# Neighbourhood attention with the meta keys spread by fours beside each row of keys: one score matmul of 176 columns, key parts of 88 rows

**Trace summary.** The page is one execution under the profiler, slowest core; times in us unless marked ns, Lnnn a source line. Parts: engine busy times, 40 slices in busy tenths (PEclk is TensorE's granted clock), DMA queues, the critical chain, the costliest instruction groups (busy, mean ns, idle before and its releaser), DMA issues.

```text
span 2455.3 us, 54078 instructions
## 1 busy us (share of the span) xinstructions
PE 2428.7 (99%) x18936; PEld 2334.8 (95%) x18936; DVE 1774.9 (72%) x3125; ACT 1164.0 (47%) x1695; POOL 587.2 (24%) x434
## 2 busy tenths in 40 slices
PE   8999999999999999999999999999999999999998
PEld 8999899999999888889999999999999999999987
DVE  6877877777777655678888878888872566666665
ACT  5444444444444444447665633333544444444443
POOL 0400000000000000004432357777777211111100
PEclk9999999999999999999999999999999999999999
DMA  8544655555555666676555545555555544455444
GB/s 277 202 161 137 207 178 183 189 177 187 186 185 190 202 183 185 184 223 193 166 173 173 176 159 171 172 176 190 172 171 172 183 159 158 159 167 160 154 160 138
DMA packets 152258, 438.25 MB, mean 178 GB/s; under 512 B 32307, under 2 KB 47068, under 8 KB 152044
## 3 DMA queue, kind: packets, MB, share of 16 engines
q1 hardware_dynamic: 148988, 424.97, 53.3%
q0 software_dynamic: 3184, 12.14, 1.8%
HBM read 434.88 MB, written 11.09 MB: 182 GB/s over the span
## 4 chain that ended last, share of the span: by engine, by line
PE 82%; DVE 8%; issue 4%; ACT 3%; DVEq 1%; DMA 1%; ACTq 0%; SPq 0%
PE bank L1099 20%; PE bank L1101 20%; PE bank L1100 20%; PE bank L1094 11%; PE bank L1095 6%; DVE wlo L1554 3%; ACT whi L623 2%; PE bank L1331 1%; PE bank L1458 1%; ACT cv L796 1%; ACT cg L796 1%; PE bank L1436 1%; PE bank L1302 1%; DVE cg L1869 1%; DVE cv L1872 1%
## 5 line engine op out<-in xcount | busy, mean ns | idle before, releaser
L1099 PE MATMUL bank<-xhl,whi 128*128 128x256 f32 (+1 forms) x4492 | 1289.9, 287 | 4.0 <-DVE wlo L1554 3.8
L1101 PE MATMUL bank<-xhl,wlo 128*128 128x256 f32 (+1 forms) x4492 | 1281.2, 285 | 0.0
L1100 PE MATMUL bank<-xhl,whi 128*128 128x256 f32 (+1 forms) x4492 | 1278.1, 285 | 0.0
L623 ACT CAST whi<-raw 128x1024 fp32r<-128x1024 f32 x784 | 810.3, 1045 | 572.6 <-PE bank L1101 428.1
L1554 DVE TENSOR_TENSOR wlo<-raw,whi 128x1024 fp32r<-128x1024 f32 x624 | 766.7, 1239 | 259.8 <-ACT whi L623 255.5
L1099 PEld LDWEIGHTS bank<-xhl,whi 128*128 128x128 f32 x4492 | 848.4, 189 | 7.9 <-DVE wlo L1554 4.0
L1101 PEld LDWEIGHTS bank<-xhl,wlo 128*128 128x128 f32 x4492 | 848.9, 189 | 0.0
L1100 PEld LDWEIGHTS bank<-xhl,whi 128*128 128x128 f32 x4492 | 847.2, 189 | 0.8 <-issue 0.2
L564 POOL TENSOR_TENSOR wlo<-raw,whi 128x1024 fp32r<-128x1024 f32 x160 | 383.9, 2407 | 126.7 <-ACT whi L623 126.7
L1094 PE MATMUL bank<-fhl,whi 128*128 128x512 f32 x928 | 330.0, 399 | 1.3 <-DVE wlo L1554 1.3
L1095 PE MATMUL bank<-fhl,wlo 128*128 128x256 f32 x960 | 264.6, 281 | 0.0
(11 more groups left out here) (289 smaller groups left out, 2527.1 us busy)
## 6 DMA issues: line engine op xcount, KB each, us to landing
raw<-w_up SPq DMA_DIRECT2D x176, 512.0 KB, 3.9
raw<-w_na SPq DMA_DIRECT2D x128, 512.0 KB, 3.6
raw<-w_ssm SPq DMA_DIRECT2D x96, 512.0 KB, 3.8
raw<-w_glu SPq DMA_DIRECT2D x96, 512.0 KB, 3.5
raw<-w_down SPq DMA_DIRECT2D x80, 512.0 KB, 3.8
raw<-w_qkv SPq DMA_DIRECT2D x48, 512.0 KB, 3.9
raw<-w_mix SPq DMA_DIRECT2D x32, 512.0 KB, 3.8
raw<-w_outa SPq DMA_DIRECT2D x32, 512.0 KB, 3.6
```

The costliest lines, as they stand in the source:

```text
L623: A.copy(whi[s][:, :], raw[s][:, :]).then_inc(sem("hi_done"), 1)
L1099: T.matmul(out, wh, mh[:, o:o + n], start=head, stop=False)
L1100: T.matmul(out, wh, ml[:, o:o + n], start=False, stop=False)
L1101: ins = T.matmul(out, wl, mh[:, o:o + n], start=False, stop=last)
```

**Starting point.**

- time, median of 3 runs: 2456.39 us (2455.29 to 2457.8)
- the profiled execution: time, span: 2457.04 us, 2455.3 us
- granted TensorE clock, mean: 0.998
- TensorE (PE) busy: 2428.7 us, 99%
- VectorE (DVE) busy: 1774.9 us, 72%
- ScalarE (ACT) busy: 1164.0 us, 47%
- GpSimd (POOL) busy: 587.2 us, 24%
- chain that ended last: PE 82%, DVE 8%, issue 4%, ACT 3%

**Reference program.**

```python
for i in range(DEPTH_2):          # even_layer, then odd_layer
    ...
def odd_layer(h, norm_g, w_in, rpb, w_out):
    u = rmsnorm(h, norm_g)
    q, k, v, z = split_cols(jnp.einsum("bld,de->ble", u, w_in), (NA_WIDTH,) * 4)
    o = neighbourhood_attention(q.reshape(shp), k.reshape(shp), v.reshape(shp), rpb)
    o = o.reshape(b, L, NA_WIDTH) * jax.nn.silu(z)
    return h + jnp.einsum("ble,ed->bld", o, w_out)

# inside neighbourhood_attention, one grid row of queries:
s = jnp.einsum("bqhd,bjkhd->bhqjk", q_row, k_rows).astype(jnp.float32) * scale
s = s + jnp.transpose(bias, (0, 2, 1, 3))[None]
s = jnp.where(col_mask[None, None, :, None, :], s, -jnp.inf)
s = s.reshape(b, h, GRID_W, kh * GRID_W)
s_m = jnp.einsum("bqhd,bkhd->bhqk", q_row, km).astype(jnp.float32) * scale
p = jax.nn.softmax(jnp.concatenate([s, s_m], axis=-1), axis=-1).astype(v.dtype)
o = (jnp.einsum("bhqj,bjhd->bqhd", p[..., :kh * GRID_W], v_rows.reshape(b, kh * GRID_W, h, d))
     + jnp.einsum("bhqm,bmhd->bqhd", p[..., kh * GRID_W:], vm))
```

**Patch.** Four meta keys stand beside each of the 4 rows of keys, so that each row has 44 columns (4 + 40 in the first block, 40 + 4 in the second) and the 176 keys are uniform. The scores of a block and head are one matmul with 176 columns; the two parts of the keys have 88 rows each in the turns and the values' product; `keyed` has two operations in place of three, `nprobs_out` one copy per head in place of two, `nvalues_in` one in place of two, and GpSimd's sum of bias and mask four operations per pair in place of six.

```diff
--- before.py
+++ after.py
@@ -33,7 +33,7 @@
 NPAIR = 16
 TAPS = 31
 BK = (P, P, TOK - 2 * P)
-NK, NR, NC = 176, 120, 40
+NK, NR, NC, NS = 176, 88, 40, 44
 STORES = ((0, 4), (4, 8), (8, 12), (12, 14), (14, 16))
 
 F32 = mybir.dt.float32
@@ -217,8 +217,8 @@
         btr = at("btr", 2 * 192, F32, n0)
         btm = at("btm", 4 * NK, F32, n0 + 3072)
         qt = at("qt", SEQ, F32, n0 + 6144)
-        kt_ = at("kt", TOK + 80, F32, n0 + 7168)
-        nvt = at("nvt", TOK + 80, F32, n0 + 1536)
+        kt_ = at("kt", 4 * 72, F32, n0 + 7168)
+        nvt = at("nvt", 2 * NK, F32, n0 + 1536)
         nz = at("nz", SEQ, F32, n0 + 9344)
         nzs = at("nzs", SEQ, F32, n0 + 10368)
         nvr = at("nvr", 4 * P, F32, n0 + 11392)
@@ -578,10 +578,12 @@
 
             pool.wait_ge(sem("mask_in"), 32)
             pool.wait_ge(sem("btr_in"), 128)
+            def by_row(t_, o, from_, n):
+                return t_[:, o:o + NK].rearrange("p (r n) -> p r n", r=4)[:, :, from_:from_ + n]
+
             for h in range(2):
                 for b_ in range(2):
-                    o = (2 * h + b_) * NK + (NR, NR + NC)[b_]
-                    ins = G.memset(btm[:, o:o + META], 0.0)
+                    ins = G.memset(by_row(btm, (2 * h + b_) * NK, (0, NC)[b_], 4), 0.0)
             ins.then_inc(sem("meta_ready"), 1)
             pool.wait_ge(sem("meta_ready"), 1)
             with pool.Fori(0, NPAIR) as i:
@@ -591,12 +593,8 @@
                     raw_ = btr[:, 192 * h:192 * h + 192].rearrange("p (r n) -> p r n", r=4)
                     for b_ in range(2):
                         m_ = cmask[:, 4 * NC * b_:4 * NC * (b_ + 1)].rearrange("p (r n) -> p r n", r=4)
-                        from_, o = raw_[:, :, (8, 0)[b_]:(8, 0)[b_] + NC], (2 * h + b_) * NK
-                        if b_ == 0:
-                            G.tensor_tensor(btm[:, o + NR + META:o + NK], from_[:, 3, :], m_[:, 3, :], ADD)
-                        r_ = (3, 4)[b_]
-                        ins = G.tensor_tensor(btm[:, o:o + r_ * NC].rearrange("p (r n) -> p r n", r=r_),
-                                              from_[:, 0:r_, :], m_[:, 0:r_, :], ADD)
+                        from_ = raw_[:, :, (8, 0)[b_]:(8, 0)[b_] + NC]
+                        ins = G.tensor_tensor(by_row(btm, (2 * h + b_) * NK, (4, 0)[b_], NC), from_, m_, ADD)
                     ins.then_inc(sem("btr_free"), 1)
 
 
@@ -1014,16 +1012,11 @@
 
             def nprobs_out(i, h):
                 act.wait_ge(sem("npt_done"), i * 2 + (h - 1))
-                A.copy(nps[h][0:NR, 0:SEQ], bank[3 + 2 * h][0:NR, 0:SEQ])
-                A.copy(nps[h][0:NK - NR, SEQ:2 * SEQ], bank[3 + 2 * h][0:NK - NR, SEQ:2 * SEQ]
-                       ).then_inc(sem("nps_ready"), 1)
+                A.copy(nps[h][0:NR, :], bank[3 + 2 * h][0:NR, :]).then_inc(sem("nps_ready"), 1)
 
             def nvalues_in(i):
                 act.wait_ge(sem("nvt_done"), i)
-                for n, rows in enumerate((NR, NK - NR)):
-                    ins = A.copy(nvr[0:rows, :].rearrange("p (b n c) -> p b n c", b=2, n=2)[:, :, n, :],
-                                 bank[2][0:rows, :].rearrange("p (b n c) -> p b n c", b=2, n=2)[:, :, n, :])
-                ins.then_inc(sem("nvr_ready"), 1)
+                A.copy(nvr[0:NR, :], bank[2][0:NR, :]).then_inc(sem("nvr_ready"), 1)
 
             def na(i, attn):
                 for j in range(8):
@@ -1425,46 +1418,37 @@
             def nscores(i):
                 pe.wait_ge(sem("bank_free"), tile("na", i, 0) + 2)
                 for b_ in range(2):
-                    for part in range(2):
-                        for h in range(2):
-                            keys = kt_[64 * h:64 * h + 64, :]
-                            if part == 0:
-                                keys = keys[:, 0:192].rearrange("p (r n) -> p r n", r=3)[:, :, 24 * b_:24 * b_ + NC]
-                                out = bank[3 + 2 * b_ + h][:, 0:NR].rearrange("p (r n) -> p r n", r=3)
-                            else:
-                                keys, out = keys[:, 192 + 40 * b_:248 + 40 * b_], bank[3 + 2 * b_ + h][:, NR:NK]
-                            ins = T.matmul(out, qt[64 * h:64 * h + 64, b_ * P:b_ * P + P], keys,
-                                           start=True, stop=True)
-                            if part:
-                                ins.then_inc(sem("nscores_done"), 1)
+                    for h in range(2):
+                        keys = kt_[64 * h:64 * h + 64, :].rearrange("p (r n) -> p r n", r=4)[:, :, 28 * b_:28 * b_ + NS]
+                        out = bank[3 + 2 * b_ + h][:, 0:NK].rearrange("p (r n) -> p r n", r=4)
+                        T.matmul(out, qt[64 * h:64 * h + 64, b_ * P:b_ * P + P], keys, start=True,
+                                 stop=True).then_inc(sem("nscores_done"), 1)
 
             def nturn(i):
                 pe.wait_ge(sem("np_ready"), i * 4)
                 for h in range(2):
                     for b_ in range(2):
                         p_ = nsc[2 * b_ + h]
-                        T.transpose(bank[3 + 2 * h][0:NR, b_ * P:b_ * P + P], p_[:, 0:NR], ident[:, :])
-                        ins = T.transpose(bank[3 + 2 * h][0:NK - NR, SEQ + b_ * P:SEQ + b_ * P + P], p_[:, NR:NK],
-                                          ident[:, :])
+                        for n in range(2):
+                            o = n * SEQ + b_ * P
+                            ins = T.transpose(bank[3 + 2 * h][0:NR, o:o + P], p_[:, n * NR:n * NR + NR], ident[:, :])
                     ins.then_inc(sem("npt_done"), 1)
 
             def nvalues(i, back=0):
                 pe.wait_ge(sem("nps_ready"), i * 2 - back * 2)
                 pe.wait_ge(sem("nvr_ready"), i - back)
                 for b_ in range(2):
-                    for n, rows in enumerate((NR, NK - NR)):
+                    for n in range(2):
                         for h in range(2):
                             c = (2 * b_ + n) * P + 64 * h
-                            ins = T.matmul(bank[7][64 * h:64 * h + 64, b_ * P:b_ * P + P], nvr[0:rows, c:c + 64],
-                                           nps[h][0:rows, n * SEQ + b_ * P:n * SEQ + b_ * P + P],
+                            ins = T.matmul(bank[7][64 * h:64 * h + 64, b_ * P:b_ * P + P], nvr[0:NR, c:c + 64],
+                                           nps[h][0:NR, n * SEQ + b_ * P:n * SEQ + b_ * P + P],
                                            start=n == 0, stop=n == 1)
                 ins.then_inc(sem("npv_done"), 1)
 
             def nvturn():
-                for b_ in range(2):
-                    T.transpose(bank[2][0:NR, 2 * b_ * P:2 * b_ * P + P], nvt[:, b_ * NR:b_ * NR + NR], ident[:, :])
-                    ins = T.transpose(bank[2][0:NK - NR, (2 * b_ + 1) * P:(2 * b_ + 2) * P],
-                                      nvt[:, 240 + 40 * b_:296 + 40 * b_], ident[:, :])
+                for n in range(4):
+                    ins = T.transpose(bank[2][0:NR, n * P:n * P + P], nvt[:, n * NR:n * NR + NR], ident[:, :])
                 ins.then_inc(sem("nvt_done"), 1)
 
             def na(i, attn, more=True):
@@ -2291,17 +2275,13 @@
                 wait_chunk_done(dve, "na", i, j)
                 from_ = pbank("na", k)
                 if to is nvt:
-                    dims, at_ = [[24, 2], [64, 3], [1, NC]], 2 * NR
-                    V.tensor_tensor(to[:, 0:at_].rearrange("p (b r n) -> p b r n", b=2, r=3),
-                                    view(from_[:, META:TOK], dims), view(r_[:, META:TOK], dims), MUL)
+                    meta, rows, dims = [[216, 2], [NS, 4], [1, 4]], [[172, 2], [NS, 4], [1, NC]], [[24, 2], [64, 4], [1, NC]]
                 else:
-                    at_ = 192
-                    V.tensor_tensor(to[:, 0:at_], from_[:, META:META + at_], r_[:, META:META + at_], MUL)
-                V.tensor_tensor(view(to[:, at_:at_ + META], [[80, 2], [1, META]]),
-                                from_[:, 0:META].unsqueeze(1).to_broadcast([P, 2, META]),
-                                r_[:, 0:META].unsqueeze(1).to_broadcast([P, 2, META]), MUL)
-                freed("na", i, k, V.tensor_tensor(to[:, at_ + META:at_ + META + 64], from_[:, 208:TOK],
-                                                  r_[:, 208:TOK], MUL))
+                    meta, rows, dims = [[68, 2], [72, 4], [1, 4]], [[72, 4], [1, 64]], [[64, 4], [1, 64]]
+                twice = [[0, 2], [4, 4], [1, 4]]
+                V.tensor_tensor(view(to[:, 0:META], meta), view(from_[:, 0:META], twice), view(r_[:, 0:META], twice), MUL)
+                freed("na", i, k, V.tensor_tensor(view(to[:, 4:TOK], rows), view(from_[:, META:TOK], dims),
+                                                  view(r_[:, META:TOK], dims), MUL))
 
             def na(i, attn, more=True):
                 if attn:
```

**Forecast.** TensorE was taken to bound the kernel where the change acts. Only the scores counted: sixteen times 0.30 us is 4.8 us, and 2456.4 less 4.8 gives 2451.6 us, range 2448.0 to 2455.8.

**Effect.** About level: a run takes 0.46% less time than it did.

| | before | after |
|---|---|---|
| time, median of 6 runs | 2456.19 us (2455.29 to 2457.8) | 2445.68 us (2444.56 to 2445.96) |
| ratio to before | | 0.9954 (95% interval 0.9944 to 0.9964) |
| the profiled execution: time, span | 2457.04 us, 2455.3 us | 2445.55 us, 2443.8 us |
| TensorE busy, weight loads busy | 2428.7 us, 2334.8 us | 2417.5 us, 2329.9 us |
| VectorE, ScalarE, GpSimd busy | 1774.9, 1164.0, 587.2 us | 1770.5, 1163.4, 583.6 us |

The kernel is 10.5 us faster by the medians, 11.5 us by the spans of the profiled executions. The change covers sixteen attentions, so this is about 0.7 us in each. The chain of waits of the kernel after, 2150 to 2180 us (start us, us, what), answers the earlier trace rows: L1444 is the values' product, L1424 the scores, L1451 the turn of the values, L1434 the turn of the probabilities. A turn is recorded once, the other float32 matmuls twice.

The account below looks back on a forecast made before the run.

Parts of the forecast that it names:

- That the turns and the values' product keep their number of matmuls and their 128 columns, and so count for nothing: Turns and values' product on TensorE: matmul count and 128 columns unchanged, only rows shared out as 88 and 88; 0 us.
- Of the scores, one matmul for a block and head in place of two, 0.30 us saved in each pair: Scores on TensorE: 8 recorded matmuls instead of 16, same columns; 0.30 us saved of 1.03, between bounds 0 and 0.52.
- The strongest way to be slower: Values' product of 1.47 us grows by a quarter, 0.37 us per pair, if 56-row parts were cheaper; about 2457.5 us.
- That what VectorE, ScalarE and GpSimd save is off the path: These engines have slack, so saving one 180 ns eviction per `keyed` and about half the 369 ns copies gains no time.

**Why the prediction was wrong.**

**The main cause, which the prediction counted as nothing.** The kernel took 2445.7 us in place of 2456.2 (ratio 0.9954, 0.9944 to 0.9964), and about 7 of the 10.5 us come from the values' product, which the prediction left at its old cost: it went from 1.47 to 1.02 us in each of the sixteen pairs of heads because its weights no longer change between 120 and 56 rows. The product is eight float32 matmuls (sixteen recorded), two key parts for each block and head. Before, its parts alternated between 120 and 56 rows, and at each change the weight loads stood still for 0.17 us; with 88 and 88 rows they run through:

| kernel | row heights in the order of issue | changes between 56 rows and more | product, us | time, us | less than before in its session, us |
|---|---|---|---|---|---|
| before | 120, 56, 120, 56 | 3 | 1.47 | 2456.2 and 2457.1 | |
| before, 120-row parts first | 120, 120, 56, 56 | 1 | 1.17 | 2452.4 | 4.7 |
| before, second part of 72 rows | 120, 72, 120, 72 | 0 | 1.03 | 2450.8 | 6.3 |
| after | 88, 88, 88, 88 | 0 | 1.02 | 2445.7 | 10.5 |
| after, second part of 56 rows | 88, 56, 88, 56 | 3 | 1.47 | 2453.1 | 3.9 |
| after, scores in two matmuls | 88, 88, 88, 88 | 0 | 1.02 | 2450.4 | 6.7 |

(The kernel before took 2457.07 us beside the four variants, and 2456.19 beside the kernel after. In the variant of 72 rows 16 keys stand in both parts, in that of 56 rows after the change 32 keys of each block are left out.) One change costs 0.45 / 3 = 0.15 us, and removing two of the three by order alone gave 0.30 us per pair. The start times of the matmuls say the same: from one pair of recorded matmuls, one for each head, to the next it is 109 ns where the height stays, and across a change 209 and then 160 ns, 0.15 us more. 120 beside 72 rows costs nothing and 88 beside 56 does, so it is not the inequality, but a change between 56 rows and one of 72, 88 or 120. The Trainium skill, "TensorEngine Tiling (Array Packing)", section Key Properties, names a mechanism that fits: "Changing tiling mode (not just tile) drains the TensorE". Its list of configurations, section Available Configurations, has arrays without row tiling and arrays of 64-row tiles; 56 rows fit the second, 72 do not. The traces agree as far as they go, with 0.17 us of idle weight loads at each such change in the product and none between 120 and 72 rows. That the array changes its mode there is inferred and not shown: the kernel names no tile, and what the array does in the gap no row shows.

**That the turns and the values' product keep their number of matmuls and their 128 columns, and so count for nothing: this step failed for the product.** The statement on the counts was true, but it priced a matmul alone, and the cost lay between matmuls. The mean durations gave no hint, 298 ns for 120 rows and 295 ns for 56. The trace of before did show it: 0.17 us of idle ahead of each group of four weight loads, put down to "issue"; the prediction looked at the idle time of the matmul rows alone. For the turns of the probabilities the step held: 120 and 56 are columns of the weights there, all with 128 rows, and no gap stood between them before.

**Of the scores, one matmul for a block and head in place of two, 0.30 us saved in each pair: right in direction, mis-sized.** The chain gives 1.03 to 0.80 us, 0.23 us; with the scores of the kernel after split again into two matmuls of 88 columns they took 1.06 us, and 3.9 of the 10.5 us were lost. The variant after with a second part of 56 rows has this term alone and gained 3.9 us too, so it is worth about 3.9 us of the forecast 4.8. The prediction leaned on modelled durations, 309 and 245 ns for the two forms, and reckoned 365 ns for 176 columns; the form came out at 335 ns, and such durations overlap, so their ratio is no ratio of cost. The start times show what the steps cost. From one pair of recorded matmuls (one for each head, 7 ns apart) to the next it is 112 ns with 88 columns (the scores split again) and 149 ns with 176. Eight steps of 112 ns against four of 149 are 0.30 us less, but the first step behind the wait ahead of the scores is 0.04 us dearer with 176 columns (254 - 149 ns against 180 - 112), and 0.26 us are left. In the kernel before, with 120 and 56 columns in turn, the steps came to 112 ns on average as well, and its weight loads started at that distance. So below some number of columns a score matmul got no cheaper; whether the weight loads set that was not tried.

**The strongest way to be slower, that 56-row parts were cheaper than 88-row parts and the product would grow by 0.37 us: the reverse.** It rightly pointed at the row heights as the open question, with the sign turned around. Cutting the second part from 88 to 56 rows, and so multiplying less, cost 6.6 of the 10.5 us.

**That what VectorE, ScalarE and GpSimd save is off the path: right.** Two copies of 367 ns became one of 578 ns, VectorE was busy 4.4 us less and GpSimd 3.6 us less, and TensorE waited for none of them in the attention. With the second part of 72 rows, where both copies per head stay, the product's 0.44 us were saved all the same. VectorE's evictions of the values went from 397 + 180 + 213 to 481 + 181 ns, 128 ns less and not the 180 ns of one eviction, which cost nothing here.

**The sum.** 0.45 us of changes of height, 0.23 us of score matmuls and about 0.02 us in the turn of the values (0.59 to 0.57 us) are the 0.70 us by which a pair got shorter (27.36 to 26.66 us); sixteen times this is 11.2 us, beside 11.5 us between the spans and 10.5 us between the medians. The variants add up in the same way: without the merged scores 6.7 us were gained, with the changes of height put back 3.9 us, together 10.6 us. The forecast of 4.8 us had only the second term.

**What to carry to other kernels.**

When TensorE bounds, read the gaps of the weight loads and not only the matmuls' durations: an idle time that recurs at each alternation of shapes, with no releaser but "issue", is worth a trial with another order. Its length is not its cost, so take the cost from the start times of the matmuls around it. Keep key parts on the same side of that step, as 88 and 88 rows or 120 and 72 rather than 120 and 56, or group the matmuls by height; a longer part can be cheaper than a short one (72 rows in place of 56 gained 6.3 us), and a reordering of loops alone gave two thirds of the gain (0.30 of 0.45 us) here. Price a small float32 matmul from the distance of the starts of its own shape in its own place, and not from durations or by columns: here 88 columns took 112 ns and twice as many 149 ns.

**What the runs showed of the hardware.**

- A change between weights of 56 rows and of 72 or more rows cost 0.15 us of TensorE's time, 0.17 us without a weight load. Between 120 and 72 rows there was none. The heights between 56 and 72 were not tried.
- The number of rows itself had no price: the product took 1.02 us with 88 and 88 rows and 1.03 us with 120 and 72.
- Ahead of the scores (64 rows, 128 columns of weights) the loads stood still for 0.17 us after 56 rows with 64 columns, and for 0.17 us after 88 rows with 64 columns too. Whether the columns of the weights alone cause such a gap was not tried by itself.
- The idle time of the loads is not the cost. Between the scores and the turn of the values (128 rows) the loads stood still for 0.09 us behind score matmuls of 88 columns and for 0.20 us behind those of 176, but the first matmul of the turn started 97 ns later than an ordinary step in both (209 - 112 and 246 - 149 ns).
- The two heads' matmuls of 64 columns of weights in the product, and those of 64 rows in the scores, start 7 ns apart; the next two start 109 ns later in the product (128 columns), and 112 or 149 ns later in the scores (88 or 176 columns).
